# Half of the merge's retention branches made between the mLSTM's projections, in a layer of a diffusion backbone on eight cores

**Trace summary.** The page is one execution under the profiler, slowest core; times in us unless marked ns, Lnnn a source line. Parts: engine busy times, 40 slices in busy tenths (PEclk is TensorE's granted clock), DMA queues, the critical chain, the costliest instruction groups (busy, mean ns, idle before and its releaser), DMA issues.

```text
span 1461.0 us, 21085 instructions; the slowest of 8 cores (1456.0 to 1461.0 us)
## 1 busy us (share of the span) xinstructions
PE 1227.8 (84%) x7009; PEld 623.4 (43%) x7009; DVE 586.3 (40%) x1297; ACT 523.8 (36%) x1046; POOL 96.7 (7%) x133
## 2 busy tenths in 40 slices
PE   1788999999988988857575542999999999999995
PEld 0334444444445655535344321444434444444442
DVE  2343111122465766646575650333484121211145
ACT  2453111111375656755555560111265111110021
POOL 1000000000000211220100100000000000000000
PEclk9999999999999999989798875999999999999997
DMA  9906966564083232102203125223311152222303
GB/s 176 225 26 101 171 118 96 94 98 76 18 202 87 45 66 37 39 22 37 37 12 55 24 36 180 51 51 58 58 30 30 30 97 47 49 40 41 60 38 135
DMA packets 20891, 105.64 MB, mean 72 GB/s; under 512 B 2098, under 2 KB 8498, under 8 KB 13234
## 3 DMA queue, kind: packets, MB, share of 16 engines
q0 software_dynamic: 12240, 77.63, 30.7%
q1 hardware_dynamic: 8546, 26.66, 5.2%
HBM read 161.98 MB, written 15.74 MB: 122 GB/s over the span
## 4 chain that ended last, share of the span: by engine, by line
PE 67%; DVE 11%; ACT 7%; issue 7%; DMA 6%; POOL 1%; DVEq 1%; ACTq 0%; SPq 0%; another core or an unknown queue 0%; POOLq 0%
PE P L513 15%; PE P L519 15%; PE P L539 13%; PE P L916 5%; PE P L932 3%; PE P L569 3%; DMA sb_adas<-w_ada 2%; PE P L764 2%; PE P L556 2%; DMA o_sc<-sb_m_Cpr 2%; PE P L935 1%; PE P L950 1%; DVE sb_acc L1015 1%; ACT sb_xT L1776 1%; DMA sb_adal<-w_ada 1%
## 5 line engine op out<-in xcount | busy, mean ns | idle before, releaser
L513 PE MATMUL P<-sb_uT,sb_ring 128*128 128x512 bf16 x1056 | 254.2, 384 | 16.1 <-ACT sb_uT L1648 15.3
L519 PE MATMUL P<-sb_uT,sb_ring 128*128 128x512 bf16 x1056 | 250.4, 380 | 0.0
L1056 DVE TENSOR_TENSOR sb_hT<-sb_sa,P 128x512 bf16<-128x512 f32 x132 | 90.8, 688 | 360.8 <-PE P L519 334.9
L539 PE MATMUL P<-sb_hT,sb_ring 128*128 128x512 bf16 x1056 | 229.4, 379 | 0.0
L1676 ACT ACTIVATE sb_sa<-P 128x512 f32<-128x512 f32 x132 | 78.5, 596 | 335.2 <-PE P L513 335.2
L513 PEld LDWEIGHTS P<-sb_uT,sb_ring 128*128 128x128 bf16 x1056 | 103.2, 99 | 142.8 <-issue 24.3
L519 PEld LDWEIGHTS P<-sb_uT,sb_ring 128*128 128x128 bf16 x1056 | 103.7, 98 | 126.1 <-issue 2.5
L539 PEld LDWEIGHTS P<-sb_hT,sb_ring 128*128 128x128 bf16 x1056 | 103.0, 98 | 125.0 <-issue 2.3
L1630 ACT ACTIVATE sb_sq<-sb_xT 128x512 f32<-128x512 f32 x96 | 57.4, 623 | 167.8 <-DVE sb_xT L1063 71.8
L569 PE MATMUL P<-sb_ring,sb_uT 128*128 128x512 bf16 x384 | 91.6, 385 | 0.4 <-DMA sb_ring<-w_rB 0.4
L1063 DVE SCALAR_TENSOR_TENSOR sb_xT<-P,sb_modG,sb_xT 128x512 f32<-128x512 f32 x48 | 36.1, 751 | 138.3 <-PE P L539 138.3
(11 more groups left out here) (232 smaller groups left out, 1385.2 us busy)
## 6 DMA issues: line engine op xcount, KB each, us to landing
sb_ring<-w_ffn POOLq DMA_DIRECT2D x22, 1024.0 KB, 9.7
sb_adal<-w_ada POOLq DMA_DIRECT2D x14, 1024.0 KB, 13.8
sb_ring<-w_ffn POOLq DMA_DIRECT2D x16, 704.0 KB, 7.2
sb_ring<-w_up POOLq DMA_DIRECT2D x8, 896.0 KB, 9.3
x_spill<-sb_xT SPq DMA_DIRECT2D x3, 2048.0 KB, 8.3
sb_xT<-x_spill SPq DMA_DIRECT2D x1, 6144.0 KB, 22.1
y<-sb_xT SPq DMA_DIRECT2D x6, 1024.0 KB, 3.8
sb_adas<-w_ada POOLq DMA_DIRECT2D x4, 1024.0 KB, 26.1
```

The source lines that it names most:

```text
L513: ins = e.matmul(out=P[pi][:], lhsT=v[:, kc, 0, q * 128:(q + 1) * 128], rhs=uT[:, kc, g_slice(g)], start=(kc == 0), stop=(kc == 7))
L519: ins = e.matmul(out=P[pi + 1][:], lhsT=v[:, kc, 1, q * 128:(q + 1) * 128], rhs=uT[:, kc, g_slice(g)], start=(kc == 0), stop=(kc == 7))
L539: ins = e.matmul(out=P[4 + k % 2][:], lhsT=v[:, f, :], rhs=hT[n][f][:, g_slice(g)], start=(f == 0), stop=(f == 21))
L1056: e.tensor_tensor(out=hT[n][2 * i + q][:, g_slice(g)], in0=sa[n][k % 2][:], in1=P[2 * (k % 2) + 1][:], op=ALU.mult).then_inc(*h_ready[n].a ...
```

**Old kernel.**

| | us |
|---|---|
| median of 3 runs | 1465.2 (1464.14 to 1467.0) |
| the profiled execution | 1462.6 |
| its span, slowest core | 1461.0 |
| PE, DVE, ACT busy | 1227.8, 586.3, 523.8 |
| mLSTM heads 1, 2, 3 (starts of the first projections) | 672.1, 729.3, 787.3 |
| tail after head 3 | 845.5 to 881.1 |
| merge | 904.1 to 1047.4 |

**Computes.**

```python
x = x + 0.5 * g1 * swiglu(modulate(rmsnorm(x)))            # FFN 1
x = x + g2 * mixer(modulate(rmsnorm(x)))
x = x + 0.5 * g3 * swiglu(modulate(rmsnorm(x)))            # FFN 2
y = rmsnorm(x)

# mixer(u): two branches over the same input, both directions each
r  = head_norm(retention(u)) * silu(rg)                    # 4 heads, 1024 channels
hm = head_norm(sigmoid(mo) * mlstm(u))                     # 4 heads, 512 channels
gates  = sigmoid(u @ w_gates)                              # 2 x 1024 channels
merged = gates[0] * (r @ w_ret_up) + gates[1] * (hm @ w_m_up)
return merged @ w_out                                      # and the last scan states
```

**Patch.** Twelve of the 24 retention branches, steps k = 0 to 11, are made whole before the merge: gate product, tanh, branch product, and DVE's (1 + tanh) * branch. The result is kept in float32 in twelve of x's 24 blocks that the mLSTM doesn't use. Head h makes steps 2h and 2h + 1 in `pe_m_b`, the tail makes steps 8 to 11 and the mLSTM-side gates of steps 0 to 3. The projections, the value products and these early groups share banks 0 to 2 in one sequence, each waiting for the reader of the third before it. All gates are tanh(z / 2) in place of the sigmoid, (1 + tanh) being twice the sigmoid; the factor of the residual, `modG[1]`, is halved for it. The merge has 68 groups over eight banks in turn. The ring's fills are regrouped: q/k and value weights of a head in one fill, and the weights of steps 0 to 11 in two fills for the retention side (`upA`) and two for the mLSTM side (`upB`). The last states' stores are issued ahead of x's return; x returns as three transfers, issued after step 11 is summed; `gate_merge` no longer asks for the stores, DVE does ahead of the output projection.

```diff
-                 + [(k, h) for h in H4 for k in ('mQ', 'mV')] + [('up', dc) for dc in range(8)]
+                 + [('mqv', 0), ('mqv', 1), ('upA', 0), ('mqv', 2), ('mqv', 3), ('upA', 1), ('upB', 0), ('upB', 1)]
+                 + [('up', dc) for dc in range(4, 8)]
...
+        PROJ = []
+        for h in H4:
+            PROJ += [('x', h, 0, 0), ('vo', h, 0), ('x', h, 0, 1), ('vo', h, 1), ('x', h, 0, 2), ('vo', h, 2), ('x', h, 1, 0), ('vo', h, 3),
+                     ('x', h, 1, 1), ('x', h, 1, 2), ('x', h, 0, 3), ('vo', h, 4), ('g', 2 * h), ('x', h, 1, 3), ('vo', h, 5),
+                     ('r', 2 * h), ('g', 2 * h + 1), ('r', 2 * h + 1)]
+        PROJ += [(i, k) for k in range(8, EARLY) for i in 'gr'] + [('mg', k) for k in range(4)]
+        def proj(*key):
+            return P[PROJ_NO[key] % 3]
...
+        MERGE = ([(k, 'mu') for k in range(4)] + [(k, i) for k in range(4, EARLY) for i in ('mg', 'mu')]
+                 + [(k, i) for k in range(EARLY, 24) for i in ('rg', 'mg', 'ru', 'mu')])
+        def early(k):
+            b = (16, 17, 18, 19, 20, 21, 22, 23, 15, 1, 2, 3)[k]
+            return xT[:, b // 8, b % 8, :]
...
         def gate_merge(e):
             e.wait_ge(*t_done.end())
-            e.wait_ge(*osc_out[0].end())
-            e.wait_ge(*osc_out[1].end())
             e.wait_ge(*osm_out.end())
...
+        def pe_early_g(e, k):
+            dc, g = DG[k]
+            w = slot(('upA', dc // 2))[:, dc % 2 * 2048 + 1024:dc % 2 * 2048 + 2048].rearrange("p (k n) -> p k n", k=8)
+            e.wait_ge(*filled(('upA', dc // 2)))
+            bank = pe_proj(e, 'g', k)
+            for kc in range(8):
+                ins = e.matmul(out=bank[:], lhsT=w[:, kc, :], rhs=uT[:, kc, g_slice(g)], start=(kc == 0), stop=(kc == 7))
+            ins.then_inc(*early_ps.at((k, 'g')))
...
@@ pe_m_b
             pe_m_t(e, h, 0)
+            pe_early_g(e, 2 * h)
             pe_m_sc(e, h, 0)
...
             pe_m_cl(e, h, 2)
+            pe_early_r(e, 2 * h)
+            pe_early_g(e, 2 * h + 1)
             if h > 0:
                 pe_m_hm(e, h - 1, 0)
             pe_m_t(e, h, 1)
             pe_m_cl(e, h, 3)
+            pe_early_r(e, 2 * h + 1)
...
@@ dve_m_b
             if h > 0:
                 dve_m_rest(e, h - 1, 9)
+            dve_early(e, 2 * h)
             dve_m_s(e, h, 3)
+            dve_early(e, 2 * h + 1)
...
@@ act_m_b
             act_m_t(e, h, 0)
+            act_early(e, 2 * h)
...
             act_m_silu(e, h, 1, 3)
+            act_early(e, 2 * h + 1)
             if h > 0:
                 act_rest(e, h, 11)
                 act_rest(e, h, 12)
...
@@ act_merge_gate
-            e.activation(out=dst[:], in_=P[mg_bank(k, 2 + i)][:], func=AF.Sigmoid).then_inc(*sig_ready.at((dc, g, i)))
+            e.activation(out=gate_of(k, i)[:], in_=bank[:], func=AF.Tanh, scale=0.5).then_inc(*sig_ready.at((k, i)))
...
@@ sp_program
-            e.wait_ge(*o_ps.after(('m', 3, 0)))
-            e.wait_ge(*m_norm.end())
-            e.wait_ge(*h_gate.after((3, 3)))
+            sp_m_out(e, 3)
             e.wait_ge(*osr_out[0].end())
             e.wait_ge(*osr_out[1].end())
-            e.dma_start(out=xT[:], in_=xs_d).then_inc(*d_xr.at('x'))
-            sp_m_out(e, 3)
+            e.wait_ge(*mg_ready.after((EARLY - 1, 'sum')))
+            for g in G3:
+                e.dma_start(out=xT[:, g], in_=xs_d[:, g]).then_inc(*d_xr[g].at('x'))
```

**Effect.** Faster: a run takes 4.1% less time than it did.

The changed kernel takes 1405.16 us (median of 4 runs, 1403.95 to 1406.49) against 1465.24 (1464.14 to 1467.0): a ratio of 0.9589, 95% interval 0.9572 to 0.9606, or 60.1 us less. The forecast of 1405 (1392 to 1424) holds it. The profiled execution took 1406.49; it entered the mLSTM 3.7 us later than the profiled execution of before (617.9 against 614.2), ahead of the moved work. Over the eight cores this point lies at 611.6 to 614.4 before and at 612.2 to 617.9 after, so stages are compared by their lengths and not by their starts.

The account below looks back on a forecast made before the run. The prediction took TensorE as the bound, back to back in the merge, with holes in the mixer. Terms -22.2 - 44.5 - 0.8 + 3 + 3 + 1.5 = -60.0 gave 1405 us against the 1465.2 median; range 1392 to 1424.

Parts of the forecast that it names:

- The stall (-22.2): Merge gate: TensorE no longer waits for head 3's stores queued behind x's return; 22.2 us gone.
- The merge (-44.5): Merge: fewer matmuls, 96.7 us by steps plus 2 for a low-clock entry, 98.8 against 143.3; 44.5 us gone.
- The output projection (-0.8): Before the output projection: the 0.9 us wait goes, as it waits for branch 21 alone; 0.8 us gone.
- Heads 1 to 3 (+3): Second half of mLSTM heads 1 to 3: early groups in holes cost +1.0 us each, ends -1.2 and +2.3.
- head 0 (+3): mLSTM head 0: smaller holes, so the early groups do not all fit; +3.0 us, ends 0 and 5.2.
- then the 2.3 vanish: Heads 1 to 3: a higher clock brings the second gate forward, removing the 2.3 us lost to its tanh before the norms.
- The tail (+1.5): Tail after the fourth head: eight early groups and four gates between its steps cost +1.5 us, ends -1.5 and +7.
- Banks, fills and x's cover (0): Three banks and regrouped ring fills costed at nothing; x's return has fifty us of cover before its first reader.
- Holes filled and the clock lifted: Rival: heads at -1.2, head 0 at 0, tail at -1.5, total -72.6, about 1393 us; chance 0.15.
- Partly unhidden: Rival: half the work moved into heads and tail is not hidden, +20.7 for +7.5, 1418 us; chance 0.20.
- The wait moves: Rival: x's return or the stores come late at the merge's end, up to 22 us back, 1427 us; chance 0.03.
- slower: Rival: the moved groups all run at the lower clock, in-order tanh stretching the heads, 1480 us; chance 0.03.

Follow-up runs that it names:

- The stores alone: The kernel before with only head 3's last-state stores issued ahead of x's return: 1439.1 us against 1460.9.
- The experiment on the tail's order: The changed kernel with ScalarE's second early tanh behind the norms, plus the tail's mg gates and last early branch behind the scan products: 1395.38 us, ratio 0.9524.
- Three banks alone: The kernel before with only projections and value products put on three banks in turn: 1460.8 us against 1460.9.
- the norms first: The changed kernel with ScalarE's second early tanh of heads 1 to 3 put behind the previous head's norms: 1395.74 us, ratio 0.9529.
- without groups: The changed kernel without the heads' early gates and branches of steps 0 to 7: 1402.3 us, ratio 0.9581.
- the products only: The changed kernel keeping TensorE's sixteen early products in the heads but leaving out their tanh and VectorE products: 1396.32 us, ratio 0.9527.

**Why the forecast was right, and where its steps were not.**

The sum came out: -60.0 forecast, -60.1 measured, and -60.5 by the stages of the two profiled executions (-22.2 - 46.6 - 0.9 + 6.6 + 2.6). The mis-sized terms are the merge (2.1 more gained than forecast), the tail (1.1 more paid) and the heads (0.6 more paid); they cancel in part.

**The stall (-22.2).** Shown. The stores alone gave -21.8.

**The merge (-44.5).** It is 96.7 for 143.3, -46.6. The count of matmuls gave 96.7 to the tenth. What failed is the added 2 us for an entry at the lower clock: the first 16 matmuls took 3.61. The tail's granted clock went from 0.69 to 0.91 with the groups in it, where the forecast argued from the old tail. (It also read the clock's dip as slices 21 to 24; the earlier trace rows has it from 21 to 28, down to 5 in the last.) The experiment on the tail's order brings the slow entry back, 5.30 for the same 16.

**The output projection (-0.8).** Its wait of 0.9 is gone.

**Heads 1 to 3 (+3) and head 0 (+3).** Together +6.6 in the profile (237.9 against 231.3), and +6.2 by leaving the groups out. Head 0 is +3.4. Heads 1, 2, 3 are +3.4, +0.7 and -0.9 on core 0, where the forecast had +1.0 for each: the sum is right and the even spread is not, though which head pays differs from core to core. Head 1, at 60.6, lies just over the 60.5 that it named as a sign. The mechanism, a tanh in order ahead of the norms, is in the trace with 2.07 and 1.64 us on ScalarE and 2.37 on TensorE. Its size was wrong. The forecast priced it at 2.3 a head, 6.9 in all, less what the clock gives back; put behind the norms it was worth 10.1. The part that the forecast had as "then the 2.3 vanish" did not occur: the clock did lift behind the holes (a projection of 343 columns took 1.33 at 798.51 in the changed kernel, where the earlier trace rows has 2.50), but the wait stood. The forecast held the norms to a fixed time and let only the gate come forward; but tanh and norms stand behind the gate's product, so they move with it, and the wait is 2.37 us in head 1, behind a slow projection, and 2.37 in head 3, behind a fast one. What the wait cost beyond itself, the lower level in the second branch behind it, was in neither of its ends. And its sign that the heads' clock would lie above 0.85 failed: it is 0.83, 0.83 and 0.85, while the norms' waits shrank from 16.9 to 7.1 us over heads 1 to 3, as it said.

**The tail (+1.5).** It is +2.6. The eight groups cost 5.8 there and the rest of the change took 3.1 off. Of the forecast's parts, the table load is a half of the 1.28 assumed (0.6 in the tail); the `mg` gate ahead of the scan product cost 1.0, for 1.3 forecast, by the kernel that moves it away (with the last early branch). The other 2.5 of the 3.1 were not isolated.

**Banks, fills and x's cover (0).** Three banks alone gave 0, and 48 us of x's later issue cost nothing. No wait for a fill stands among TensorE's waits in heads, tail or merge.

**The rivals.** "Holes filled and the clock lifted", at 1393, is near what the kernel is with the norms first: 1395.74. It needed one line's order that the change doesn't have. Its terms are not met one by one even so: heads 1 to 3 are -7.0 where it had -3.6, head 0 is +3.5 and the tail +2.5 where it had 0 and -1.5. "Partly unhidden" is true of 12.0 of the 41.5 us moved (6.2 in the heads, 5.8 in the tail), where its case was 20.7. "The wait moves" and "slower" left no trace.

What stays open: that filler on TensorE shortens the heads is shown by comparing the kernels without groups and with the products only, and the groups that run at the higher level behind it are in the rows. The mean clock of a stretch does not price it: with three banks it fell to 0.82 at no cost. Why the hole ahead of the projection is 3.55 us in one head and 2.53 in another, of one kernel with the same instructions, is not settled, nor is where head 0 loses its time.

**What to carry to other kernels.**

Work moved into holes has two prices to be read apart: the engine that does it (here less than nothing: heads and tail were 5.0 us shorter with the products than without) and the in-order engine that takes its result (here 10.1 us in the wrong order, and nothing that shows in the right one). Put the taker's instruction behind whatever the bounding engine waits for next. And before any work is moved, look at what is queued ahead of the small transfer that everybody waits for; one moved line was 22 of the 60 us.

**What the chip showed that was not expected.**

- More matmuls in the same heads made the kernel faster: 128 more of 512 columns took the ratio from 0.9581 to 0.9527 and the clock of heads 1 to 3 from 0.82 to between 0.85 and 0.88.
- The same 170 matmuls of the tail took 27.51 us or 31.09, in two kernels that differ in the heads ahead of it alone.
- The same projection of 512 columns took 1.9 us behind a hole of 2.53 us and 3.6 behind one of 3.55, in one execution on one core.
- A stretch may show a lower clock and cost nothing, where VectorE sets the pace: with three banks the first half of head 2 had 0.87 in place of 0.97, in the same total time.
- Shortening a tail by 1.0 us lengthened the stage behind it by 1.7, by the clock at its entry alone.
